# One block for branch merge, output projection and MLP: the projection's first operands made ready during the merge

## The chip, the cores and the metric

The kernel runs on one core of a Trainium2 chip. It is one launch that computes a whole decoder layer. The metric is the device time of that launch in microseconds (us). A core has five engines with their own instruction streams, which meet only at semaphores: TensorE (PE, the matmuls, with its weight loads shown as PEld), VectorE (DVE), ScalarE (ACT), GpSimd (POOL) and SyncE (SP, which here issues every DMA).

## The reference

The layer normalises its input, projects it, runs three token mixers beside each other (stick-breaking attention, an SSD, cross-attention into a memory), and joins them. The part around the change is the end of the mixer and the channel sub-layer:

```python
merged = (gates[:, :, 0] * (y_sb @ w_sb_out[layer])
          + gates[:, :, 1] * (y_ssd @ w_ssd_out[layer])
          + gates[:, :, 2] * (y_mem @ w_mem_out[layer]))
mix = merged @ w_o[layer]
h = h + rms_norm(mix, norm_mix_post[layer])

u = rms_norm(h, norm_mlp_pre[layer])
ff = jnp.square(jax.nn.relu(u @ w_up[layer])) @ w_down[layer]
h = h + rms_norm(ff, norm_mlp_post[layer])
```

All is float32, with 1024 tokens, a width of 1024 and a hidden width of 4096.

## The kernel before

Every float32 product is made of three fp32r matmuls: each operand is split into a rounded part (`hi`) and the rest (`lo`), and hi·hi, hi·lo and lo·hi are added in PSUM (`split3`). So each operand costs two elementwise instructions before TensorE may use it: a rounding, and a subtraction that gives the rest.

The program is a row of stages. Each opens a block of its own: the five engines run their parts, meet at a barrier when all are done, and go on to the next block. Two stages matter here.

`merge_branches` works in four parts of 16 slots each: the attention branch, two halves of the SSD branch, and the memory branch. A part makes eight output blocks of 128 features by 1024 tokens, numbered n = 0 to 31 over all parts; a block takes two slots (in the first four slots of a part two blocks run interleaved). For block n, TensorE adds 48 matmuls into one of two PSUM slots, VectorE multiplies them by the gate (`multiply`, line 1950, counted in `multiplied`), GpSimd adds the product to `merged` (`add`, line 1716, counted in `summed`), and GpSimd splits the weights of block n + 3 (lines 1707 and 1710). TensorE begins block n only when block n - 2 has been multiplied. ScalarE takes the sigmoid of each gate (line 1849). The branch outputs `y` of a part are loaded, rounded by ScalarE (line 1845) and subtracted by VectorE (line 1943); the last part's are all in place by its fourth slot. The order of work on each engine is written out slot by slot by functions such as `multiply_slot` and `split_slot`; a slot counts TensorE's work, and other engines run through their slot lists as their waits let them.

`mix_and_mlp` is the next block. `merged`, which lies in SBUF feature-major, is the stationary operand of the output projection: for a token tile t of 128 tokens and a feature block k, six matmuls (`products`, line 2205; two column halves of three) multiply it with 128 rows of `w_o`. The eight row blocks k of `w_o` are loaded by SyncE into three raw slots (line 2122), rounded by ScalarE (line 2310, counted in `o_hi`) and subtracted by VectorE (line 2385, counted in `o_split`). The token tiles of `merged` are rounded and subtracted likewise (lines 2306 and 2380, `m_hi` and `m_split`). TensorE takes token tiles 0 and 1 together, k by k, waiting for `o_split` at each k, and then tiles 2 to 7 one after the other:

```python
for k in range(KB):
    pe.wait_ge(o_split, k + 1)
    for t in range(2):
        if k == 0:
            pe.wait_ge(m_split, t + 1)
        last = products(t, k)
```

Behind a finished token tile stand the root of its mean square (ScalarE), the scaling and the residual sum with a tile of `x` (VectorE, `add_to_x`), the second normalisation (`normalize`), eight transposes on TensorE (`turn`, line 2214), and the split of the transposed tile for the MLP (`vh`, `vl`). Then 32 blocks of the up projection (line 2242) alternate with the down projection (line 2278) until the end.

Of the kernel before, what the change touches and what calls it, by code (L numbers as in the profile page):

```python
# [11 lines left out]

# [34 lines left out]
@contextmanager  # L47
def stage(nc):

    with nc.cleanup_on_exit(), ExitStack() as ctx:  # L50
        yield ctx

# [1463 lines left out]
def merge_branches(nc, w_out, proj, kv, y, squares, ssd_gain, merged, consts):  # L1516
# [10 lines left out]
    with stage(nc) as ctx:  # L1527
        def sb(n, shape, dt=F32):
            return ctx.enter_context(nc.sbuf_tensor(f"mg_{n}", shape, dt))

        def sem(n):
            return nc.alloc_semaphore(f"mg_{n}")

        def ps_(n, shape):
            return ctx.enter_context(nc.psum_tensor(f"mg_{n}", shape, F32))

        w_raw = sb("w", [P, W_RAW, D])
        w_hi, w_lo = sb("wh", [P, W_KEPT, KB, P], F32R), sb("wl", [P, W_KEPT, KB, P], F32R)
        raw = sb("raw", [P, RAW, S])
        yh, yl = sb("yh", [P, KB, S], F32R), sb("yl", [P, KB, S], F32R)  # L1540
        gate = sb("gate", [P, 2, S])
        ssq, rstd, gain = sb("ssq", [P, S]), sb("rstd", [P, 2, S]), sb("gain", [P, GROUPS * GB])
        qT, kT, vT = sb("qT", [P, DB, HALF]), sb("kT", [P, DB, M]), sb("vT", [P, DB, M])
        qh, ql = sb("qh", [P, DB, HALF], F32R), sb("ql", [P, DB, HALF], F32R)
        kh, kl = sb("kh", [P, DB, M], F32R), sb("kl", [P, DB, M], F32R)
        vh, vl = sb("vh", [P, MB, M], F32R), sb("vl", [P, MB, M], F32R)
        top, less, total, share = (sb(n, [P, 2]) for n in ("top", "less", "total", "share"))
        e, prob = sb("e", [P, M]), sb("prob", [P, M])
        pth, ptl = sb("pth", [P, MB, HALF], F32R), sb("ptl", [P, MB, HALF], F32R)
        y_tile = sb("y", [P, HALF])  # L1550
        ps, ps_s, ps_t = ps_("ps", [P, 2, S]), ps_("pss", [P, HALF]), ps_("pst", [P, HALF])
        ps_y, ps_n = ps_("psy", [P, HALF]), ps_("psn", [P, HALF])

        w_loaded, w_hi_done, w_split, w_used = [sem(f"wld{s}") for s in range(W_RAW)], sem("whi"), sem("wsplit"), sem("wused")
        y_loaded = [sem(f"yld{s}") for s in range(RAW)]
        y_normed, y_hi, y_split, block_used = (sem(n) for n in ("ynormed", "yhi", "ysplit", "bused"))
        gate_loaded, gate_done = [sem(f"gld{s}") for s in range(2)], sem("gdone")
        multiplied, summed = sem("mult"), sem("summed")
        gain_loaded, ssq_loaded, g_summed, g_rooted, g_inverted = (
            sem(n) for n in ("gain", "ssqld", "gsum", "groot", "ginv"))  # L1560
        q_loaded, q_hi, q_split, k_loaded, k_hi, k_split = (
            sem(n) for n in ("qld", "qhi", "qsplit", "kld", "khi", "ksplit"))
        v_loaded, v_turned, v_hi, v_split = (sem(n) for n in ("vld", "vturned", "vhi", "vsplit"))
        scores, topped, lessened, e_done, inverted, prob_done = (
            sem(n) for n in ("scores", "topped", "less", "e", "inverted", "prob"))
        turned, pt_hi, pt_split, y_mm, y_out = (sem(n) for n in ("turned", "pthi", "ptsplit", "ymm", "yout"))
        stored = sem("stored")

        def memory_step(slot):

            return divmod(slot - MA0, PERIOD) if MA0 <= slot < MA0 + UNITS * PERIOD + 2 else (None, None)

        def last_slot(n):

            return n // KB * PART + 3 if n % KB < 2 else 2 * n + 1

        def multiply_slot(n):

            return last_slot(n) if n % KB == 0 else last_slot(n) + 1

        def split_slot(kk):

            return kk // KB * PART - 1 + kk % KB // 2

        def is_normed(kk):

            return KB <= kk < 3 * KB

        def norm_slot(kk):

            k, begin = kk % KB, kk // KB * PART
            return begin - 6 + k if k < 4 else begin + (-1, 1, 1, 2)[k - 4]

        def sigmoid_slot(n):

            p, i = n // KB, n % KB // 2
            return p * PART + (2, 6, 9, 13)[i]

        def y_slot(kk):

            k, begin = kk % KB, kk // KB * PART
            return begin - PART + 5 + 2 * k if k < RAW else begin + (0, 0, 1)[k - RAW]

        block = ctx.enter_context(nc.Block())

        @block.sync
        def _(sp):
            def load_w(n):
                if n >= W_RAW:
                    sp.wait_ge(w_split, n - W_RAW + 1)  # L1610
                sp.dma_start(w_raw[:, n % W_RAW], w_out[n]).then_inc(w_loaded[n % W_RAW], 16)

            def load_y(kk):
                if kk >= RAW:
                    sp.wait_ge(y_split, kk - RAW + 1)
                if kk >= 3 * KB:
                    h, d = (kk - 3 * KB) // DB, kk % DB
                    sp.wait_ge(stored, 16 * (2 * (2 * h + 1) + d + 1))
                sp.dma_start(raw[:, kk % RAW], y[kk]).then_inc(y_loaded[kk % RAW], 16)

            def load_gate(n):
                if n >= 2:
                    if n - 2 < KB:
                        sp.wait_ge(multiplied, n - 1)
                    else:
                        sp.wait_ge(summed, n - 1 - KB)
                sp.dma_start(gate[:, n % 2], proj[G0 + gates_of[n // KB] * KB + n % KB]).then_inc(gate_loaded[n % 2], 16)

            def load_squares(g):
                if g:  # L1630
                    sp.wait_ge(g_summed, 2 * g)
                sp.dma_start(ssq[:], squares[g]).then_inc(ssq_loaded, 16)

            def load_q(u):
                h, half = u // 2, u % 2
                if u:
                    sp.wait_ge(q_split, u)
                src = proj[MQ0 + h * DB:MQ0 + (h + 1) * DB].rearrange("k p n -> p k n")[:, :, half * HALF:(half + 1) * HALF]
                sp.dma_start(qT[:], src).then_inc(q_loaded, 16)

            def load_k(h):
                if h:
                    sp.wait_ge(k_split, h)
                sp.dma_start(kT[:], kv[h * DB:(h + 1) * DB].rearrange("k p n -> p k n")).then_inc(k_loaded, 16)

            def load_v(h):
                if h:
                    sp.wait_ge(v_turned, h)
                sp.dma_start(vT[:], kv[KB + h * DB:KB + (h + 1) * DB].rearrange("k p n -> p k n")).then_inc(v_loaded, 16)

            def store_memory(u, d):
                h, half = u // 2, u % 2
                sp.wait_ge(y_out, 2 * u + d + 1)
                sp.dma_start(y[Y_MEM + h * DB + d][:, half * HALF:(half + 1) * HALF], y_tile[:]).then_inc(stored, 16)

            load_w(0)
            load_y(0)
            load_w(1)
            for kk in range(1, 5):
                load_y(kk)  # L1660
            load_gate(0)
            load_w(2)
            for kk in range(5, KB):
                load_y(kk)
            load_gate(1)
            load_k(0)
            load_q(0)
            load_v(0)
            sp.dma_start(gain[:], ssd_gain).then_inc(gain_loaded, 16)
            load_squares(0)  # L1670
            load_w(3)
            for slot in range(SLOTS):
                for u in range(UNITS):
                    for d in range(DB):
                        if slot == MA0 + PERIOD * (u + 1) + d + 1:
                            store_memory(u, d)
                for kk in range(KB, N):
                    if slot == y_slot(kk):
                        load_y(kk)
                for n in range(2, N):  # L1680
                    if slot == multiply_slot(n - 2) + 1:
                        load_gate(n)
                for n in range(4, N):
                    if slot == 2 * (n - 3) + 1:
                        load_w(n)
                for u in range(1, UNITS):
                    if slot == MA0 + PERIOD * (u - 1) + 1:
                        load_q(u)
# [10 lines left out]
        def _(pool):  # L1699
# [18 lines left out]
            for n in range(3):  # L1718
                split_w(n)
# [869 lines left out]
```

## Time and profile before

| what | us |
|---|---|
| three timed runs | 2849.68, 2852.52, 2852.73 |
| their median | 2852.52 |
| span of the profiled execution, first to last instruction | 2851.7 |
| TensorE busy in that span | 2723.9 (96%) |
| VectorE, GpSimd, ScalarE busy | 1502.1, 1438.5, 972.0 |

The profile states the span of the profiled execution and no separate time for it; what lies around the span is taken from the timed runs. The merge begins at about 1600 us of the span and the output projection at 2042 us; the up projection begins at 2137 us. The profile is read from the stretch around 2030 us outwards: first the busy time and the clock of that stretch, then the chain of waits through it, then the single instructions of each engine before and behind it.

### The profile page before, as it was taken

How to read it: one execution, taken by the hardware profiler on the slowest of the kernel's cores; microseconds unless marked ns; L12 is line 12 of the kernel's file. 1: busy time of each engine (PE TensorE's matmuls, PEld its weight loads, DVE VectorE, ACT ScalarE, POOL GpSimd, SP SyncE). 2: the span in 40 equal slices, each digit the busy share in tenths (PEclk: the TensorE clock that was granted, in tenths of full speed). 3: DMA queues.
4: the chain of work that ended last, by engine and by line, in shares of the span. 5: the costliest groups of instructions: out<-in, count | busy, mean ns of one | idle time of the engine just before them, and what ended most of it. 6: DMA issues, size and time to landing. Idle time of an engine off the chain costs nothing. (4 is left out here: it accounts for less than half of the span.)

```text
span 2851.7 us, 34579 instructions
## 1 busy us (share of the span) xinstructions
PE 2723.9 (96%) x13268; PEld 2268.3 (80%) x13268; DVE 1502.1 (53%) x1523; ACT 972.0 (34%) x1679; POOL 1438.5 (50%) x777
## 2 busy tenths in 40 slices
PE   6999979999999999799999699999899999999998
PEld 5888868888888888588888577788687888888886
DVE  5100036776677666588888566633265334334343
ACT  4100134444444444576766345432241101101002
POOL 2466435445444544388878534456116535435443
PEclk9999989999999999899999899999999999999999
DMA  3444244243424341567666534333222111111113
GB/s 126 153 166 150 104 114 124 89 137 93 126 89 126 104 126 45 150 197 208 191 203 183 211 140 155 141 135 124 104 111 89 52 38 60 45 45 59 37 48 115
DMA packets 169122, 335.96 MB, mean 118 GB/s; under 512 B 15489, under 2 KB 96001, under 8 KB 168961
## 3 DMA queue, kind: packets, MB, share of 16 engines
q1 hardware_dynamic: 168960, 333.76, 36.2%
q8 instruction: 108, 1.77, 0.3%
q14 instruction: 54, 0.43, 0.1%
HBM read 244.97 MB, written 88.74 MB: 117 GB/s over the span
## 5 line engine op out<-in xcount | busy, mean ns | idle before, releaser
L948 POOL TENSOR_TENSOR sb_beta<-sb_beta,sb_rest 128x128 f32<-128x128 f32 (+7 forms) x128 | 164.1, 1282 | 380.6 <-DVE sb_rest L1004 380.6
L786 PE MATMUL sb_psg<-uh,sb_wh 128*128 128x512 f32 x768 | 306.9, 400 | 12.9 <-POOL sb_wl L934 12.9
L786 PE MATMUL sb_psg<-uh,sb_wl 128*128 128x512 f32 x768 | 313.1, 408 | 0.0
L786 PE MATMUL sb_psg<-ul,sb_wh 128*128 128x512 f32 x768 | 306.7, 399 | 0.0
L2189 POOL TENSOR_TENSOR ff_mh<-ff_w,one 128x1024 fp32r<-128x1024 f32 x32 | 73.4, 2295 | 399.1 <-PE ff_ps L2242 305.2
L1004 DVE TENSOR_TENSOR_SCAN sb_rest<-sb_rest 128x128 f32<-128x128 f32 (+7 forms) x128 | 181.7, 1419 | 138.4 <-ACT sb_rest L896 137.6
L1738 PE MATMUL mg_ps<-mg_yh,mg_wh 128*128 128x512 f32 x512 | 207.7, 406 | 28.0 <-DVE mg_yl L1943 27.3
L2360 ACT ACTIVATE ff_sq<-ff_ps 128x1024 f32<-128x1024 f32 x32 | 32.9, 1028 | 519.2 <-PE ff_ps L2242 519.2
L2466 DVE TENSOR_TENSOR ff_total<-ff_ps,ff_total 128x1024 f32<-128x1024 f32 x112 | 137.0, 1223 | 133.1 <-PE ff_ps L2278 132.3
L1738 PE MATMUL mg_ps<-mg_yh,mg_wl 128*128 128x512 f32 x512 | 202.4, 395 | 0.0
L1738 PE MATMUL mg_ps<-mg_yl,mg_wh 128*128 128x512 f32 x512 | 202.0, 395 | 0.0
L2242 PE MATMUL ff_ps<-ff_vh,ff_mh 128*128 128x512 f32 x512 | 199.5, 390 | 0.9 <-DVE ff_vl L2417 0.9
L2278 PE MATMUL ff_ps<-ff_dnh,ff_fh 128*128 128x512 f32 x512 | 199.5, 390 | 0.0
L2278 PE MATMUL ff_ps<-ff_dnh,ff_fl 128*128 128x512 f32 x512 | 199.4, 389 | 0.0
L2242 PE MATMUL ff_ps<-ff_vl,ff_mh 128*128 128x512 f32 x512 | 199.3, 389 | 0.0
L2242 PE MATMUL ff_ps<-ff_vh,ff_ml 128*128 128x512 f32 x512 | 199.3, 389 | 0.0
L2278 PE MATMUL ff_ps<-ff_dnl,ff_fh 128*128 128x512 f32 x512 | 199.2, 389 | 0.0
L2450 DVE TENSOR_TENSOR ff_sq<-ff_sq 128x1024 f32<-128x1024 f32 x32 | 59.4, 1856 | 246.0 <-ACT ff_sq L2360 245.9
L786 PEld LDWEIGHTS sb_psg<-uh,sb_wh 128*128 128x128 f32 x768 | 145.7, 190 | 38.7 <-POOL sb_wl L934 13.3
L786 PEld LDWEIGHTS sb_psg<-ul,sb_wh 128*128 128x128 f32 x768 | 145.3, 189 | 31.6
L394 PE MATMUL fr_ps<-uh,fr_wh 128*128 128x512 f32 (+1 forms) x416 | 157.3, 378 | 13.3 <-DVE ul L553 13.3
L786 PEld LDWEIGHTS sb_psg<-uh,sb_wl 128*128 128x128 f32 x768 | 145.5, 189 | 27.4
(279 smaller groups left out, 7211.5 us busy)
## 6 DMA issues: line engine op xcount, KB each, us to landing
sb_w<-in_w_in SPq DMA_DIRECT2D x48, 512.0 KB, 5.1
scratch_proj<-sb_out SPq DMA_DIRECT2D x48, 512.0 KB, 3.0
sb_k<-scratch_qk SPq DMA_DIRECT2D x64, 256.0 KB, 6.3
ssd_arow<-scratch_decay SPq DMA_DIRECT2D x32, 512.0 KB, 5.4
mg_w<-in_w_branch SPq DMA_DIRECT2D x32, 512.0 KB, 4.3
mg_raw<-scratch_y SPq DMA_DIRECT2D x32, 512.0 KB, 5.0
mg_gate<-scratch_proj SPq DMA_DIRECT2D x32, 512.0 KB, 3.3
ff_w<-in_w_up SPq DMA_DIRECT2D x32, 512.0 KB, 3.4
```

The source lines that it names most:

```text
L394: last = nc.tensor.matmul(ps[:, b % 2, cols], l[:, s, k], r[:, k, cols], start=(k == 0 and j == 0), stop=(k == KB - 1 and j == 2))
L786: last = nc.tensor.matmul(ps_g[:, h], l[:, s, k], r[:, k, h * HALF:(h + 1) * HALF], start=(k == 0 and j == 0), stop=(k == KB - 1 and j == 2))
L948: nc.gpsimd.tensor_tensor(beta[:, i % 3, 0:cols], beta[:, i % 3, 0:cols], rest[:, i % 3, 0:cols], ALU.mult).then_inc(weighted, 1)
L1004: nc.vector.tensor_tensor_scan(kept, kept, kept, 1.0, ALU.mult, ALU.bypass).then_inc(scanned, 1)
L1738: last = nc.tensor.matmul(ps[:, s, cols], l[:, w, k], r[:, k, cols], start=(k == 0 and j == 0), stop=(k == KB - 1 and j == 2))
L2189: nc.gpsimd.tensor_tensor(hi, raw[:, slot], consts["one"][:].broadcast_to([P, D]), ALU.mult).then_inc(w_hi, 1)
L2242: last = nc.tensor.matmul(acc[:, UP_PS[b % 2], cols], l[:, up_slot(b), k], r[:, k, cols], start=(k == 0 and j == 0), stop=(k == KB - 1 and ...
L2278: last = nc.tensor.matmul(acc[:, DOWN_PS[n % 2], cols], l[:, b % KEPT, columns(t)], r[:, b % KEPT, cols], start=(b == of[0] and j == 0), s ...
L2360: nc.scalar.activation(square[:, b % 2], acc[:, UP_PS[b % 2]], ACT.Relu).then_inc(positive, 1)
L2450: nc.vector.tensor_tensor(square[:, b % 2], square[:, b % 2], square[:, b % 2], ALU.mult).then_inc(squared, 1)
L2466: nc.vector.tensor_tensor(total[:, t], acc[:, DOWN_PS[n % 2]], total[:, t], ALU.add).then_inc(added, 1)
```

## The change

The two stages become one block. Each function now returns its five engine programs, and `layer` opens one block in which an engine runs the merge's program and then, with no barrier between them, the projection's.

The merge's program calls three hooks of the projection slot by slot. SyncE loads `w_o` blocks 0 to 2 in slot 52 and 3 to 5 in slot 58. ScalarE rounds blocks 0 to 2 in slot 55 and block 3 in slot 60; VectorE subtracts them in slots 56 and 61. The token tiles 0 and 1 of `merged` are split in three pieces by feature blocks: k = 0 to 3, k = 4 to 6, and k = 7, each as soon as GpSimd has summed the blocks it holds (ScalarE slots 57 and 63, VectorE slots 58 and 64, the last piece behind the merge). Blocks 4 to 7 of `w_o` are split behind the merge. TensorE waits for the pieces at k = 0, 4 and 7.

The buffers of both stages share SBUF: the split `w_o` blocks 0 to 3 lie where the memory attention's buffers were, blocks 4 to 7 where the merge's `yh` was (so they wait for the merge's last matmul, `w_used` at 32), and the loads of gains and of `x` wait for that matmul and for the sum of block 31. The PSUM slots of the projection are renumbered to fit. No computation is added or left out; the first two token tiles are split by six instructions a kind in place of two.

```diff
...
+    wh = [dnh[:, k] for k in range(KEPT)] + [fh[:, k] for k in range(KEPT)]
+    wl = [dnl[:, k] for k in range(KEPT)] + [fl[:, k] for k in range(KEPT)]
...
+    FIRST, SECOND, THIRD = slice(0, 4), slice(4, 7), slice(7, 8)
+    M_PIECES = [(t, ks) for ks in (FIRST, SECOND, THIRD) for t in range(2)] + [(t, slice(0, KB)) for t in range(2, TB)]
+    M_AT = {(t, k): n for n, (t, ks) in enumerate(M_PIECES) for k in range(ks.start, ks.stop)}
...
+    def early_loads(sp, slot):
+        if slot == 52:
+            sp.wait_ge(merge.y_split, N_Y)
+            for k in range(3):
+                load_w(sp, k)
+        if slot == 58:
+            for k in range(3, 6):
+                load_w(sp, k)
...
-            for k in range(KB):
-                load_w(k)
...
+        for k in range(6, KB):
+            load_w(sp, k)
+        sp.wait_ge(merge.w_used, N_Y)
+        sp.wait_ge(merge.summed, N_Y - MERGED_LAST)
+        for dst_, src in ((gain, mix_gain), (gains[:], mlp_gain)):
...
-                    if k == 0:
-                        pe.wait_ge(m_split, t + 1)
+                if k in (FIRST.start, SECOND.start, THIRD.start):
+                    pe.wait_ge(m_split, M_AT[t, k] + 1)
...
+    def round_m(act, n):
+        t, ks = M_PIECES[n]
+        act.wait_ge(merge.summed, N_Y - 2 * KB + ks.stop)
...
+    def round_w(act, k):
         act.wait_ge(w_loaded[k % RAW], 16 * (k // RAW + 1))
+        if k >= KEPT:
+            act.wait_ge(merge.w_used, N_Y)
+        nc.scalar.activation(wh[k], raw[:, k % RAW], ACT.Copy).then_inc(o_hi, 1)
+
+    def early_rounds(act, slot):
+        if slot == 55:
+            for k in range(3):
+                round_w(act, k)
+        if slot == 57:
+            for n in range(0, 2):
+                round_m(act, n)
+        if slot == 60:
+            round_w(act, 3)
+        if slot == 63:
+            for n in range(2, 4):
+                round_m(act, n)
...
+    def early_rests(dve, slot):
+        if slot == 56:
+            for k in range(3):
+                rest_of_w(dve, k)
+        if slot == 58:
+            for n in range(0, 2):
+                rest_of_m(dve, n)
+        if slot == 61:
+            rest_of_w(dve, 3)
+        if slot == 64:
+            for n in range(2, 4):
+                rest_of_m(dve, n)
...
+            @block.vector
+            def _(dve):
+                merging.vector(dve, early)
+                mixing.vector(dve)
```

VectorE's order where the merge's last part meets the projection; `mg_gate` with L1950 (now L1969) is the gate product, `mg_yl` the rest of a branch output, `ff_ml` the rest of a piece of `merged`, `ff_wl` the rest of a `w_o` block. Before:

```order
L1943 TENSOR_TENSOR mg_yl<-mg_raw,mg_yh 128x1024 x6
L1950 TENSOR_TENSOR mg_gate<-mg_ps,mg_gate 128x1024 x8
L50 UNCONDITIONAL_BRANCH
L2376 UNCONDITIONAL_BRANCH
L2380 TENSOR_TENSOR ff_ml<-merged,ff_mh 128x1024
L2385 TENSOR_TENSOR ff_wl<-ff_w,ff_wh 128x1024
```

And now, where `ff_dnl` and `ff_fl` are the places of the rests of `w_o` blocks 0 to 3 and 4 to 7:

```order
L1962 TENSOR_TENSOR mg_yl<-mg_raw,mg_yh 128x1024 x6
L1969 TENSOR_TENSOR mg_gate<-mg_ps,mg_gate 128x1024 x3
L2428 TENSOR_TENSOR ff_dnl<-ff_w,ff_dnh 128x1024 x3
L1969 TENSOR_TENSOR mg_gate<-mg_ps,mg_gate 128x1024
L2423 TENSOR_TENSOR ff_ml<-merged,ff_mh 128x512 x2
L1969 TENSOR_TENSOR mg_gate<-mg_ps,mg_gate 128x1024 x2
L2428 TENSOR_TENSOR ff_dnl<-ff_w,ff_dnh 128x1024
L1969 TENSOR_TENSOR mg_gate<-mg_ps,mg_gate 128x1024
L2423 TENSOR_TENSOR ff_ml<-merged,ff_mh 128x384 x2
L1969 TENSOR_TENSOR mg_gate<-mg_ps,mg_gate 128x1024
L2428 TENSOR_TENSOR ff_fl<-ff_w,ff_fh 128x1024 x2
L2423 TENSOR_TENSOR ff_ml<-merged,ff_mh 128x128 x2
```

Eight subtractions moved in front of the last gate products, three of them directly in front of that of block 27, and the two branches at the block's end are gone.

SyncE's DMAs over the same place; `mg_gate` is a gate, `mg_w` a merge weight, `ff_w` a `w_o` block, `ff_total` now also the place of gain and `x`. Before:

```order
L1611 DMA mg_w<-in_w_branch 128x1024 x2
L1627 DMA mg_gate<-scratch_proj 128x1024 x2
L1611 DMA mg_w<-in_w_branch 128x1024
L1627 DMA mg_gate<-scratch_proj 128x1024 x2
L50 UNCONDITIONAL_BRANCH
L2117 UNCONDITIONAL_BRANCH
L2122 DMA ff_w<-in_w_o 128x1024 x8
L2150 DMA ff_gain<-in_norm_mix_post 128x1024
```

And now:

```order
L1632 DMA mg_w<-in_w_branch 128x1024 x2
L1648 DMA mg_gate<-scratch_proj 128x1024
L2138 DMA ff_w<-in_w_o 128x1024 x3
L1648 DMA mg_gate<-scratch_proj 128x1024
L1632 DMA mg_w<-in_w_branch 128x1024
L2138 DMA ff_w<-in_w_o 128x1024 x3
L1648 DMA mg_gate<-scratch_proj 128x1024 x2
L2138 DMA ff_w<-in_w_o 128x1024 x2
L2178 DMA ff_total<-in_norm_mix_post 128x1024
```

The first six weight loads moved in front of gate loads of the last part: three in front of the gate of block 27, three in front of those of blocks 30 and 31.

## Rows read from the trace of the kernel before

**Rows 1.** Busy time by stretch (us): engines with counts, granted clock, DMA share, GB/s.

```profile
1990.00:2010.00 20.00, 20.00 (x90) 16.57 (x89) 2.02 (x2) 2.12 (x2) 12.04 (x6) 1.00 0.23 79
2030.00:2042.00 12.00, 0.93 (x5) 0.43 (x3) 3.57 (x3) 3.26 (x4) 2.34 (x1) 0.71 0.34 132
2042.00:2060.00 18.00, 17.84 (x71) 14.53 (x72) 10.78 (x10) 7.94 (x8) 0.00 (x0) 0.91 0.77 258
2080.00:2137.00 57.00, 57.00 (x272) 47.34 (x271) 38.24 (x40) 23.75 (x40) 8.61 (x4) 1.00 0.28 109
2153.00:2400.00 247.00, 247.00 (x1089) 204.33 (x1090) 102.57 (x66) 27.21 (x26) 131.33 (x51) 1.00 0.16 52
```

**Rows 2.** Chain that ended last, in order of time: start us, us, what.

```profile
2035.92 0.06 issue
2035.98 3.79 DMA ff_w<-in_w_o
...
2039.80 1.06 ACT ff_wh L2310
...
2040.88 1.24 DVE ff_wl L2385
...
2042.16 34.72 PE ff_ps L2205 x144
2076.88 0.87 PE ff_ps L2214 x8
...
2147.39 0.76 DVE ff_u L2405
```

**Rows 3.** Timeline of PE at the boundary: start us, us, engine, line, operation.

```profile
2030.32 0.39 PE L1738 MATMUL mg_ps<-mg_yl,mg_wh 128*128 128x512 f32 x1
2030.54 0.39 PE L1738 MATMUL mg_ps<-mg_yh,mg_wl 128*128 128x512 f32 x1
2042.16 0.80 PE L2205 MATMUL ff_ps<-ff_wh,ff_mh 128*128 128x512 f32 x1 [11.23 <-DVE ff_wl L2385]
...
2046.04 0.39 PE L2205 MATMUL ff_ps<-ff_wl,ff_mh 128*128 128x512 f32 x1
```

**Rows 4.** Timeline of DVE, POOL, ACT and SP in the merge's last part.

```profile
1976.57 1.23 DVE L1950 TENSOR_TENSOR mg_gate<-mg_ps,mg_gate 128x1024 f32<-128x1024 f32 x1 [9.66 <-PE mg_ps L1738]
1987.45 1.22 DVE L1950 TENSOR_TENSOR mg_gate<-mg_ps,mg_gate 128x1024 f32<-128x1024 f32 x1 [9.65 <-PE mg_ps L1738]
...
2030.97 1.23 DVE L1950 TENSOR_TENSOR mg_gate<-mg_ps,mg_gate 128x1024 f32<-128x1024 f32 x1 [9.65 <-PE mg_ps L1738]
1978.01 2.39 POOL L1716 TENSOR_TENSOR merged<-merged,mg_gate 128x1024 f32<-128x1024 f32 x1
...
1988.75 2.39 POOL L1716 TENSOR_TENSOR merged<-merged,mg_gate 128x1024 f32<-128x1024 f32 x1 [4.02 <-DVE mg_gate L1950]
...
2032.27 2.34 POOL L1716 TENSOR_TENSOR merged<-merged,mg_gate 128x1024 f32<-128x1024 f32 x1 [8.49 <-DVE mg_gate L1950]
1994.40 1.06 ACT L1849 ACTIVATE mg_gate<-mg_gate 128x1024 f32<-128x1024 f32 x1 [9.69 <-DMA mg_gate<-scratch_proj]
1966.70 3.04 SPq L1627 DMA_DIRECT2D mg_gate<-scratch_proj  x2
```

**Rows 5.** The tile of raw `w_o` blocks: its DMAs' time to landing.

```profile
DMA to landing us min/median/max: 3.5/4.7/5.5
```

**Rows 6.** DVE and POOL side by side at the last part's start, same columns.

```profile
1939.61 2.36 DVE L1943 TENSOR_TENSOR mg_yl<-mg_raw,mg_yh 128x1024 fp32r<-128x1024 f32 x2 [7.47 <-ACT mg_yh L1845]
1944.36 10.73 DVE L1943 TENSOR_TENSOR mg_yl<-mg_raw,mg_yh 128x1024 fp32r<-128x1024 f32 x4
1944.52 3.31 POOL L1716 TENSOR_TENSOR merged<-merged,mg_gate 128x1024 f32<-128x1024 f32 x1 [5.58 <-DVE mg_gate L1950]
```

**Rows 7.** ACT and DVE from the first finished token tile on, same columns.

```profile
2064.56 1.03 ACT L2314 ACTIVATE ff_sq<-ff_ps 128x1024 f32<-128x1024 f32 x1 [6.98 <-PE ff_ps L2205]
2071.88 0.75 DVE L2405 TENSOR_SCALAR ff_u<-ff_tile,ff_mstats 128x1024 f32<-128x1024 f32 x1
```

More of the change, by code:

```diff
@@ L11 @@
 from contextlib import ExitStack, contextmanager
+from dataclasses import dataclass
+from typing import Any
 import concourse.bass as bass
@@ L51, in stage @@
         yield ctx
+@dataclass
+class Programs:
+    sync: Any
+    gpsimd: Any
+    tensor: Any
+    scalar: Any
+    vector: Any
+@dataclass
+class MergeSignals:
+    y_split: Any
+    w_used: Any
+    summed: Any
+@dataclass
+class EarlyMix:
+    loads: Any
+    rounds: Any
+    rests: Any
 def split3(hi, lo):
@@ new lines, in passes, with begin, two_blocks @@
+                    if n % KB == KB - 1 and h == 1 and k < KB - 1:
+                        last.then_inc(block_used, 1)
+            return last
+        def begin(n):
+            pe.wait_ge(w_split, n + 1)
+            if n >= 2:
+                pe.wait_ge(multiplied, n - 1)
+        def two_blocks(n, pair):
+            for m in (n, n + 1):
+                if pair == 0:
+                    begin(m)
+                last = passes(m, (2 * pair, 2 * pair + 1), range(2))
+                if pair == KB // 2 - 1:
+                    last.then_inc(w_used, 1)
@@ new lines, in score @@
+        def score(u, j):
+            c = u * STEPS + j
+            pe.wait_ge(q_split, u + 1)
+            pe.wait_ge(k_split, u // 2 + 1)
+            if c:
+                pe.wait_ge(e_done, c)
+            for d in range(DB):
+                for x, (l, r) in enumerate(split3((qh, kh), (ql, kl))):
+                    last = nc.tensor.matmul(ps_s[:, 0:M], l[:, d, j * P:(j + 1) * P], r[:, d],
+                                            start=(d == 0 and x == 0), stop=(d == DB - 1 and x == 2))
+            last.then_inc(scores, 1)
@@ new lines, in turn, with turn_values @@
+        def turn(u, j):
+            c = u * STEPS + j
+            pe.wait_ge(prob_done, c + 1)
+            if c:
+                pe.wait_ge(pt_split, c)
+            for m in range(MB):
+                last = nc.tensor.transpose(ps_t[:, m * P:(m + 1) * P], prob[:, m * P:(m + 1) * P], consts["ident"][:])
+            last.then_inc(turned, 1)
+        def turn_values(h):
+            pe.wait_ge(v_loaded, 16 * (h + 1))
+            if h:
+                pe.wait_ge(y_out, 4 * h)
+            for m in range(MB):
+                for d in range(DB):
+                    last = nc.tensor.transpose(ps_y[:, m * M + d * P:m * M + (d + 1) * P], vT[:, d, m * P:(m + 1) * P],
+                                               consts["ident"][:])
+            last.then_inc(v_turned, 1)
@@ new lines, in weigh_values @@
+        def weigh_values(u, d):
+            pe.wait_ge(pt_split, STEPS * (u + 1))
+            pe.wait_ge(v_split, u // 2 + 1)
+            if 2 * u + d:
+                pe.wait_ge(y_out, 2 * u + d)
+            for m in range(MB):
+                for x, (l, r) in enumerate(split3((vh, pth), (vl, ptl))):
+                    last = nc.tensor.matmul(ps_y[:], l[:, m, d * P:(d + 1) * P], r[:, m],
+                                            start=(m == 0 and x == 0), stop=(m == MB - 1 and x == 2))
+            last.then_inc(y_mm, 1)
@@ new lines, in sum_squares @@
+        def sum_squares(g, half):
+            pe.wait_ge(ssq_loaded, 16 * (g + 1))
+            if 2 * g + half:
+                pe.wait_ge(g_rooted, 2 * g + half)
+            nc.tensor.matmul(ps_n[:], consts["ones"][:], ssq[:, half * HALF:(half + 1) * HALF],
+                             start=True, stop=True).then_inc(g_summed, 1)
+        for slot in range(SLOTS):
+            u, j = memory_step(slot)
+            if u is not None:
+                if u and j < 2:
+                    weigh_values(u - 1, j)
+                if u < UNITS:
+                    if j:
+                        turn(u, j - 1)
+                    if j < STEPS:
+                        score(u, j)
+                    if j == 3 and u % 2 == 0:
+                        turn_values(u // 2)
+            for g in range(GROUPS):
+                if slot in (STAT_AT[g], STAT_AT[g] + 1):
+                    sum_squares(g, slot - STAT_AT[g])
+            p, i = divmod(slot, PART)
+            if i < 4:
+                two_blocks(p * KB, i)
+            else:
+                n, h = slot // 2, slot % 2
+                if h == 0:
+                    begin(n)
+                last = passes(n, range(KB), (h,))
+                if h:
+                    last.then_inc(w_used, 1)
```

1601 lines of the change are left out of this document (761 added, 840 removed).

## The prediction

> **What bounds the kernel now.** I first read the busy time by stretch around the place that the change touches, since the whole-kernel share (TensorE busy 96%) says nothing of one place. TensorE is busy all through each stretch but those of the boundary: 20.00 of 20.00 us before 2010, 57.00 of 57.00 from 2080, 247.00 of 247.00 from 2153 at a granted clock of 1.00; but 0.93 of 12.00 us between 2030 and 2042, at a mean clock of 0.71, and from 2042 to 2060 the clock is still at 0.91 on average [rows 1]. So TensorE is the bound before and behind this hole, and the hole is time of the kernel.
>
> The chain of waits tells what fills it. Nothing of the next stage starts before 2035.98; then a load of `w_o` takes 3.79 us, its rounding 1.06, its subtraction 1.24, and TensorE runs from 2042.16 for 34.72 us without another wait in the chain [rows 2]. The reader is to see two things: the first 5 us are the tail of the merge (gate product, sum) and the barrier, and the other 6 a serial preparation that nothing overlaps.
>
> TensorE's timeline gives the exact edges. The last merge matmuls start at 2030.32 and 2030.54, 0.22 to 0.23 apart, so the next would have started at 2030.77. The first of the projection starts at 2042.16, and the eleventh at 2046.04 [rows 3].
>
> **The change part by part.** *The hole.* If the projection's first operands lie ready, its first matmul follows at 2030.77 and not at 2042.16: 11.39 us.
>
> *The slow restart.* From 2042.16 to the eleventh matmul are 3.88 us for ten intervals. Later in the stage 144 matmuls with the slow start take 34.72 us [rows 2]; without it, 134 intervals take 34.72 − 3.88 = 30.84, that is 0.230 each at most (my finer reading of the single starts is 0.228), and ten would take 2.28. TensorE had been idle for 11.23 us before, and the granted clock in that stretch is the lower of its two levels (1.2 of 2.4 GHz) for part of the time. Without the idle time I expect no drop: 3.88 − 2.28 = 1.60 us. The sum is 12.99 us, provided that TensorE then waits for nothing new. That is what the rest of this part has to show.
>
> *Early loads.* A block of the merge lasts 10.88 us (gate products at 1976.57 and 1987.45), a slot 5.44. Slot 52's loads are issued behind the gate of block 26, at about 1967.1; the two gate issues that stood there took 3.04 us with the wait between them [rows 4]. Their wait on the branch outputs is met by then, because the last of those subtractions stand on VectorE in front of the gate products that this gate load waits behind. They land in 3.5 to 5.5 us, measured when several were issued together [rows 5], so the third by about 1973.5; the gate of block 27 behind them has until about 1985.
>
> *Early splits of `w_o`.* ScalarE needs 3 × 1.06 us, ending before 1980. VectorE takes three subtractions between the gate products of blocks 26 and 27, that is after 1977.8. A subtraction takes 2.36/2 = 1.18 us alone; beside GpSimd's work it took 10.73/4 = 2.68, and GpSimd's own instruction 3.31 where it takes 2.39 otherwise [rows 4, 6]. GpSimd is at work there (sum at 1978.01, then a weight split), so between 3.5 and 8.0 us; I take the upper one, since the nearest row is the contended one: done at 1985.8, ahead of the gate product at 1987.45. Were that product late, the block that needs its PSUM slot begins at about 1998.3, one block later; the cover is 10.9 us. The Trainium skill, page "SBUF — State Buffer", section "Who interferes with whom", states that a VectorE instruction with two SBUF inputs and a GpSimd instruction that reads SBUF exclude each other for a whole instruction. By that rule the two queues would run one after the other and the gate product would come about half a microsecond late; the rows agree that both engines lengthen, and TensorE feels neither.
>
> *Early pieces of `merged`.* Blocks 24 to 27 are summed at 1988.75 + 2.39 = 1991.1; ScalarE is behind its sigmoid until 1995.5 [rows 4]. Half-size roundings and subtractions were not seen; between nothing and a full-size 1.06 and 2.68 each, they end between 1995.5 and 2003, and are needed at 2030.77. The second pieces wait for the sum of block 30, one block before the sum at 2032.27, so about 2023.8; two roundings and two subtractions at full-size prices end by 2031.3, at the 384/1024 share by about 2026. They stand in front of the last gate product (2030.97): nearest to the smaller size, so no delay; at full size 0.3 us on a product that TensorE no longer waits for. Block 3 of `w_o` is split about 2012.
>
> *Behind the merge.* TensorE needs 12 matmuls × 0.228 = 2.74 us for a k, so it asks for k = 4 at 2041.7, k = 5 at 2044.5, k = 6 at 2047.2, k = 7 at 2049.9 and token tile 2 at 2052.7. Offer: blocks 4 and 5 are rounded from 2030.95 to 2033.1; subtracted behind the last gate product (to 2032.2) beside GpSimd's sum, 2 × 2.68 at most, by 2037.6. The third pieces wait for that sum (2034.6, with the lengthening 2035.6) and cost under 1 us each pair. Block 6 has landed long before; its split ends by 2040. Block 7's load waits for the subtraction of block 4 (2034.9), lands by 2040.4 and is split by 2042.7: 7.2 us early. Tile 2's piece follows by 2045. Gain and `x`, five loads, are issued about 2036; at 5.5 us for the last of a few, and twice that as a bound, they land by 2047 to 2051; the first sum with `x` comes about 3 us behind the first finished token tile at 2051.3.
>
> *Behind that.* The order is the same as before on every engine. The first token tile's chain runs from 2064.56 to the normalised tile at 2072.6 [rows 7], and the transposes that need it start at 2076.88 [rows 2]: 4.2 us of room that moves along. The later stop, where the last transposes wait for the normalisation of tile 7 (2147.39, rows 2), depends on TensorE's pace only and moves along too; the change neither shortens nor lengthens it.
>
> **The sum.** 2851.7 − 12.99 = 2838.7 us of span. The median of the timed runs is 0.8 us above the span; I take that as what lies around it: 2839.5 us.
>
> **The rivals.** *One late operand (chance 0.08).* The work behind the merge is a single file through VectorE, and contention or a slow load could spend its 7.2 us. For: the load of block 7 hangs on a subtraction. Against: all ends above are already taken at their slow values. If it is late by 3 to 6 us, TensorE waits that long and may restart at the lower clock for part of 1.6 us: 2842.5 to 2847, about 2844.5.
>
> *The preparation is not early (0.04).* Were the first operands to wait for something that ends with the merge, the serial 6.1 us of load, rounding and subtraction [rows 2] would start at 2030.9 instead of 2035.98 and only 5.1 us would go: 2847.4, no change within the 0.2% (5.7 us) that a measurement of this kernel can tell. Against: no wait of blocks 0 to 3 is on such an event.
>
> *VectorE's single file holds the merge up (0.03).* Three subtractions now stand in front of the gate product of block 27, waiting for loads. If those came so late that the product ends after 1998.3, TensorE stops there, us for us. It starts to cost at a landing of about 1990, 23 us behind the issue, and the kernel is slower than before only 13 us later; the slowest landing seen was 5.5 us [rows 5]. If it did happen through two such stops of some 12 us it would be about 2863.
>
> **How the numbers follow.** The forecast, all 13 us gained, has 0.85. Its own spread is 3.05 us over three runs before, so 2836 to 2842. The range adds the middle of the late operand: 2836 to 2844; about 0.1 is left above and a few hundredths below. Faster by over 0.2% means below 2846.8: 0.85 and nearly all of the 0.08, 0.93. Within 0.2%: 0.04. Slower: 0.03.
>
> **What would show it.** Right: in the new trace TensorE's idle time in front of the first projection matmul is under 0.1 us, the stretch around it has a clock of 1.00, and that matmul takes 0.39 and not 0.80 us; the gate product of block 27 does not move against TensorE's slots; waits at k = 4 to 7 are absent; the stop at tile 7 stays as long as it was. Wrong: an idle time of TensorE for a rest of `w_o` or a piece of `merged`, a merge block that begins late, or a first-tile chain that now ends behind TensorE's tile 2.

## The result, and the profile after

| | before | after |
|---|---|---|
| median of the runs, us | 2853.27 (20 runs) | 2857.36 (20 runs) |
| ratio after to before | | 1.0012, 95% interval 1.0007 to 1.0018 |
| span of the profiled execution, us | 2851.7 | 2856.8 |

The change makes the kernel slower by about 4 us (by the interval 2 to 5). One of the 20 runs before, of 3082.29 us, was slow and is left out of the ratio. The forecast was 2839.5 us, with a chance of 0.93 for faster; a difference this small counts there as no change (within 0.2%), which had 0.04. The boundary did what the prediction said. The loss is somewhere else.

The chain of waits of the changed kernel (start us, us, what), from the merge's last part to the first MLP blocks. L1758 is the merge, L2231 the output projection, L2268 the up and L2304 the down projection:

```profile
1955.43 75.81 PE mg_ps L1758 x333
...
2031.25 32.93 PE ff_ps L2231 x144
...
2140.34 33.67 PE ff_ps L2268 x144
2174.01 22.40 PE ff_ps L2304 x96
2196.41 22.26 PE ff_ps L2268 x96
```

Merge and projection follow each other on TensorE with nothing between them: the load, the rounding and the subtraction of [rows 2] are gone from the chain, and the 144 matmuls take 32.93 us in place of 34.72. The long run of the up projection starts at 2140.34, where the one before stood at 2152.96: 12.62 us earlier. The last two rows are the surprise. Here is the same place of the chain before, a stretch of which the prediction read only the busy time and the clock:

```profile
2152.96 32.94 PE ff_ps L2242 x144
2185.90 21.80 PE ff_ps L2278 x96
2207.70 21.77 PE ff_ps L2242 x96
```

Ninety-six matmuls took 21.77 to 21.80 us and now take 22.26 to 22.40, without a wait in either. There are 16 groups of each kind in the MLP: 16 × 0.60 + 16 × 0.50 = 17.6 us. The spans give the same: from the start of the 144 to the end are 2851.7 − 2152.96 = 698.74 us before and 2856.8 − 2140.34 = 716.46 after, 17.72 more. And −12.62 + 17.72 = +5.10, which is the whole difference of the spans.

The windows of the changed kernel, columns as in [rows 1]:

```profile
2031.00:2049.00 18.00, 18.00 (x81) 14.79 (x80) 9.62 (x8) 5.37 (x7) 3.33 (x1) 1.00 0.42 146
2140.30:2387.30 247.00, 246.96 (x1062) 199.29 (x1063) 94.74 (x64) 26.10 (x25) 125.44 (x49) 1.00 0.16 52
```

The reader is to see that TensorE is busy all the time and its granted clock is 1.00 (the 2.4 GHz level) in the MLP, before as after, and that yet 1062 matmuls fit into 247 us where there were 1089 [rows 1]. A busy share cannot show such a loss: the engine is "busy" with slower matmuls. The groups of TensorE's instructions can (busy us, mean ns of one, idle before):

```profile
L2304 PE MATMUL ff_ps<-ff_dnh,ff_fh 128*128 128x512 f32 x512 | 202.3, 395 | 0.0
...
L2268 PE MATMUL ff_ps<-ff_vh,ff_mh 128*128 128x512 f32 x512 | 201.9, 394 | 0.9 <-DVE ff_vl L2475 0.9
```

And of the kernel before, where matmuls of the same shape in the attention stage (L786) and in the merge (L1738) stand beside that of the up projection:

```profile
L786 PE MATMUL sb_psg<-uh,sb_wl 128*128 128x512 f32 x768 | 313.1, 408 | 0.0
...
L1738 PE MATMUL mg_ps<-mg_yh,mg_wh 128*128 128x512 f32 x512 | 207.7, 406 | 28.0 <-DVE mg_yl L1943 27.3 <-issue 0.7
...
L2242 PE MATMUL ff_ps<-ff_vh,ff_mh 128*128 128x512 f32 x512 | 199.5, 390 | 0.9 <-DVE ff_vl L2417 0.9
```

Before the change the page already held one shape at 390, 406 and 408 ns. A mean takes in the single slow matmuls of a group. The durations of one in ns, as minimum/median/maximum, tell more:

```profile
L786 PE MATMUL sb_psg<-uh,sb_wl x768: 387/396/628, 376.4 to 1147.1; 128*128 128x512 f32 x192
...
L1738 PE MATMUL mg_ps<-mg_yh,mg_wh x512: 387/389/799, 1599.8 to 2030.1; 128*128 128x512 f32 x171
```

The medians are 396 ns in the attention stage and 389 in the merge, as in the up projection. That was the hint; the means alone put the merge on the wrong side of it.

TensorE's timeline at the boundary answers to [rows 3], with 0.23 us from the last merge matmul to the first of the projection, and 0.39 us for that one:

```profile
2030.86 0.39 PE L1758 MATMUL mg_ps<-mg_yh,mg_wl 128*128 128x512 f32 x1
2031.09 0.39 PE L2231 MATMUL ff_ps<-ff_dnh,ff_mh 128*128 128x512 f32 x1
```

VectorE's, from the gate product of block 26 to the last pieces, answers to [rows 4]:

```profile
1976.88 1.23 DVE L1969 TENSOR_TENSOR mg_gate<-mg_ps,mg_gate 128x1024 f32<-128x1024 f32 x1 [9.66 <-PE mg_ps L1758]
1978.03 7.58 DVE L2428 TENSOR_TENSOR ff_dnl<-ff_w,ff_dnh 128x1024 fp32r<-128x1024 f32 x3
1987.77 1.23 DVE L1969 TENSOR_TENSOR mg_gate<-mg_ps,mg_gate 128x1024 f32<-128x1024 f32 x1 [2.15 <-PE mg_ps L1758]
1996.59 1.29 DVE L2423 TENSOR_TENSOR ff_ml<-merged,ff_mh 128x512 fp32r<-128x512 f32 x2 [7.60 <-ACT ff_mh L2332]
...
2024.68 1.03 DVE L2423 TENSOR_TENSOR ff_ml<-merged,ff_mh 128x384 fp32r<-128x384 f32 x2 [3.05 <-ACT ff_mh L2332]
...
2032.44 4.56 DVE L2428 TENSOR_TENSOR ff_fl<-ff_w,ff_fh 128x1024 fp32r<-128x1024 f32 x2
...
2037.44 2.36 DVE L2428 TENSOR_TENSOR ff_fl<-ff_w,ff_fh 128x1024 fp32r<-128x1024 f32 x2
```

### The profile page after: what moved, and what is told of

Same layout as the page of the kernel before. It is cut to its first block and busy times, and to the rows that moved or that the text cites. A ratio compares the mean times of both kernels' runs of the same rounds, so it can differ in the third digit from the quotient of the medians.

```text
span 2856.8 us, 34575 instructions
## 1 busy us (share of the span) xinstructions
PE 2742.9 (96%) x13268; PEld 2271.5 (80%) x13268; DVE 1495.8 (52%) x1527; ACT 972.2 (34%) x1683; POOL 1442.3 (50%) x777
## 5 line engine op out<-in xcount | busy, mean ns | idle before, releaser
L1758 PE MATMUL mg_ps<-mg_yh,mg_wh 128*128 128x512 f32 x512 | 207.4, 405 | 28.1 <-DVE mg_yl L1962 27.4
L2268 PE MATMUL ff_ps<-ff_vh,ff_mh 128*128 128x512 f32 x512 | 201.9, 394 | 0.9 <-DVE ff_vl L2475 0.9
L2304 PE MATMUL ff_ps<-ff_dnh,ff_fh 128*128 128x512 f32 x512 | 202.3, 395 | 0.0
L2304 PE MATMUL ff_ps<-ff_dnh,ff_fl 128*128 128x512 f32 x512 | 202.3, 395 | 0.0
L2304 PE MATMUL ff_ps<-ff_dnl,ff_fh 128*128 128x512 f32 x512 | 202.3, 395 | 0.0
L1758 PE MATMUL mg_ps<-mg_yl,mg_wh 128*128 128x512 f32 x512 | 202.2, 395 | 0.0
L1758 PE MATMUL mg_ps<-mg_yh,mg_wl 128*128 128x512 f32 x512 | 201.9, 394 | 0.0
L2268 PE MATMUL ff_ps<-ff_vh,ff_ml 128*128 128x512 f32 x512 | 201.8, 394 | 0.0
L2268 PE MATMUL ff_ps<-ff_vl,ff_mh 128*128 128x512 f32 x512 | 201.5, 394 | 0.0
```

Source lines behind the costliest of these rows:

```text
L1758: last = nc.tensor.matmul(ps[:, s, cols], l[:, w, k], r[:, k, cols], start=(k == 0 and j == 0), stop=(k == KB - 1 and j == 2))
L2268: last = nc.tensor.matmul(acc[:, UP_PS[b % 2], cols], l[:, up_slot(b), k], r[:, k, cols], start=(k == 0 and j == 0), stop=(k == KB - 1 and ...
L2304: last = nc.tensor.matmul(acc[:, DOWN_PS[n % 2], cols], l[:, b % KEPT, columns(t)], r[:, b % KEPT, cols], start=(b == of[0] and j == 0), s ...
```

## The experiments

What did the change alter for a matmul of the MLP? Its shape, its type, its count and its order are the same. What differs is where its operands lie in SBUF. The MLP's buffers are multiples of 1024 bytes per partition, except three small tensors: `gains` (32 bytes), `mstats` (192) and `stats` (96). Before, they lie behind `vh`, `vl`, `mh`, `ml` and ahead of `dnh`, `dnl`, `fh`, `fl`; now they lie behind `vh`, `mh`, `ml`, `dnh`, `dnl` and ahead of `vl`, `fh`, `fl`. Their sum is 320 = 256 + 64 bytes. So before, the moving and the stationary operand of every MLP matmul began at the same byte modulo 256 (both 192 in the up, both 0 in the down projection), and now the down projection multiplies a moving `dnh` or `dnl` at 192 with a stationary `fh` or `fl` at 0, and the up projection has a moving `vl` at 0 against `mh` at 192. (In the profile's operand pairs the moving one stands first.) In the merge before, both begin at 192; in the attention's projection the weights begin 32 bytes behind the moving `uh` and `ul`. The theory: the offset between the two operands sets the pace. Its rivals: the far ends of SBUF at which they lie, or the new program itself (one block, other PSUM slots, other code).

**`aligned`: the three small tensors behind the large ones, in the changed kernel.**

```diff
-    gains = sb("gains", [P, KB])
-    m_stats, stats = sb("mstats", [P, 6, TB]), sb("stats", [P, 3, TB])
     vl = sb("vl", [P, KB, S], F32R)
     fh, fl = sb("fh", [P, KEPT, S], F32R), sb("fl", [P, KEPT, S], F32R)
     square = sb("sq", [P, 2, S])
     total = sb("total", [P, TB, D])
+    gains = sb("gains", [P, KB])
+    m_stats, stats = sb("mstats", [P, 6, TB]), sb("stats", [P, 3, TB])
```

> The changed kernel with three small tensors (gains, two of statistics, 320 bytes a partition) allocated behind all others, so that vl, fh, fl, square and total lie 320 bytes lower and every operand of the MLP's matmuls has the same address modulo 512 bytes (192). Buffers stay where they were otherwise. Theory A (offset): the MLP's matmuls became slower because vl, fh and fl lie at another offset modulo some hundred bytes than vh, mh, ml, dnh, dnl. Then groups of 96 MLP matmuls go back from 22.26 to 22.40 us to 21.77 to 21.80, and the time to 2853.3 - 13 = 2840 us. Theory B (place): they became slower because of which far regions of SBUF the two operands lie in. Then 22.3 to 22.4 stays and the time is about 2857. Theory C (program): it is the joined block, the pause that TensorE no longer has, or the renumbered PSUM. Then as B, 2857.

Measured: 2839.14 us (2834.93 to 2840.86), the kernel before, measured beside it, 2856.14; ratio 0.9941, interval 0.9927 to 0.9955. Its chain:

```profile
2030.40 32.69 PE ff_ps L2231 x144
...
2138.72 32.94 PE ff_ps L2268 x144
2171.65 21.76 PE ff_ps L2304 x96
2193.41 21.76 PE ff_ps L2268 x96
```

Three allocations in another order, no instruction changed: the groups are back at 21.76 us. The new program and its places far out in SBUF (shifted by 320 bytes) are still there, so neither of them is the cause.

**`layout_alone`: the kernel before, with two blocks and its own order of work, but the changed kernel's places in SBUF for the second stage.**

```diff
-        vh, vl = sb("vh", [P, KB, S], F32R), sb("vl", [P, KB, S], F32R)
+        vh = sb("vh", [P, KB, S], F32R)
...
+        dnh, dnl = sb("dnh", [P, KEPT, D], F32R), sb("dnl", [P, KEPT, D], F32R)
         gains = sb("gains", [P, KB])
+        m_stats, stats = sb("mstats", [P, 6, TB]), sb("stats", [P, 3, TB])
+        vl = sb("vl", [P, KB, S], F32R)
+        fh, fl = sb("fh", [P, KEPT, S], F32R), sb("fl", [P, KEPT, S], F32R)
...
```

> The kernel before, two blocks, its order and its PSUM numbers, with only the changed kernel's SBUF layout of the second stage (wh and wl as slices of dnh, dnl, fh, fl; tile, gain, u and the turned tile as slices of total; gains and statistics in front of vl). Theories A and B: the hole of 11.2 us stays, groups of 96 MLP matmuls take 22.26 to 22.40 us, some 17 us more over 3072 matmuls, about 2870 us. Theory C: groups at 21.8 us and 2853 us.

Measured: 2868.66 us (2868.12 to 2870.45), ratio 1.0047, interval 1.0035 to 1.006. Its chain, with the projection as late as in [rows 2] and still slow at its start:

```profile
2040.34 35.14 PE ff_ps L2203 x144
...
2152.48 33.67 PE ff_ps L2240 x144
2186.15 22.40 PE ff_ps L2276 x96
2208.55 22.27 PE ff_ps L2240 x96
```

The layout by itself makes the groups as long as in the changed kernel, to 0.01 us. The four kernels are the two edits, each with and without the other; spans in us:

| | old layout or `aligned` | changed layout | layout costs |
|---|---|---|---|
| work as before | 2851.7 | 2868.6 (`layout_alone`) | 16.9 |
| work as changed | 2837.1 (`aligned`) | 2856.8 (after) | 19.7 |
| work saves | 14.6 | 11.8 | |

These are spans of single executions, and stages that no edit touched differ by some us between them. Counted from the start of the merge's last matmul to the end, the four are 821.2, 839.6, 807.1 and 825.9 us, in the table's order: the layout costs 18.4 and 18.8 us, the work saves 14.1 and 13.7. The medians beside the kernel before say the same more coarsely: `aligned` is 17.0 us faster (13 to 21 by its interval), `layout_alone` 12.5 us slower (10 to 17).

**`offsets`: matmuls alone, 96 for each pair of buffers.** The kernel leaves out the rest of the layer. Eight stationary and eight moving buffers, `a` to `h`, lie 0, 64, 128, ... 448 bytes behind a multiple of 512. A line of 96 uses one stationary and one moving buffer, or takes two offsets in a pattern of three, as `split3` does:

```python
nc.tensor.matmul(ps[...], st["bbb"[i % 3]][:, i // 3 % 8 * P:(i // 3 % 8 + 1) * P], mv["aaa"[i % 3]][...], ...)
```

> Only matmuls: 23 lines of 96 fp32r matmuls of 128x128 by 128x512, each with a new stationary tile, no other engine at work meanwhile; the rest of the computation is left out and the output is x. Stationary and moving tensors lie at offsets a to h = 0, 64, ... 448 bytes modulo 512; lines differ only in which offsets are used, and three mix two offsets within three matmuls as hi and lo do. Theory A: lines with equal offsets take 21.8 us, those with unequal ones 22.2 to 22.4 or more, and the line at which it starts tells the granularity. Theories B and C: all lines take 21.8 us.

Measured in one run, in the chain (L97 to L101 are the stationary offsets 0, 64, 128, 192, 256 against a moving one at 0; L105 to L107 the moving offsets 64, 128, 192 against a stationary one at 0; L112 both at 192; L113 a stationary one at 192 with moving ones at 192, 0, 192 in turn; L117 both at 0, both at 192, both at 0 in turn):

```profile
53.72 21.76 PE ps L97 x96
75.48 22.40 PE ps L98 x96
97.88 22.31 PE ps L99 x96
120.19 21.98 PE ps L100 x96
142.17 21.77 PE ps L101 x96
...
230.63 21.99 PE ps L105 x96
252.61 22.30 PE ps L106 x96
274.92 22.41 PE ps L107 x96
...
385.83 21.79 PE ps L112 x96
407.62 22.27 PE ps L113 x96
...
496.06 22.19 PE ps L117 x96
```

Where all 96 matmuls have the same two offsets, the pace depends on the stationary operand's offset minus the moving one's, modulo 256: 0 costs nothing (both at 192 is as fast as both at 0), 64 costs 0.64 us per 96 (6.7 ns each), 128 costs 0.55, 192 costs 0.22. It has a sign: a moving operand 64 further on reads as 192 (21.99), one 192 further on as 64 (22.41). The two patterns of the changed kernel come out as they do there: the down projection has a difference of 0 − 192, that is 64 (22.40), the up projection the 192/0/192 pattern (22.27). No other engine is at work during these lines, so none is needed for the loss. L117 bounds the rule: there each matmul's own two operands have a difference of 0, and the line still takes 0.42 us more than L101. Taking turns between buffers costs nothing by itself (`aligned` does it at 21.76 us), so the offsets of a matmul's neighbours count too.

**`shift128`: the changed kernel with 128 bytes of filler ahead of `vl`**, which makes the down projection's difference 192.

```diff
     m_stats, stats = sb("mstats", [P, 6, TB]), sb("stats", [P, 3, TB])
+    fit = sb("fit", [P, 32])
     vl = sb("vl", [P, KB, S], F32R)
```

> The changed kernel with 128 bytes more in front of vl, so that vl, fh, fl lie at 128 modulo 256 instead of 0, against 192 of the others. Theory A in the form that the run of matmuls alone gave (cost by the stationary address minus the moving one, modulo 256: 0 -> 21.76, 64 -> 22.40, 128 -> 22.31, 192 -> 21.98 us per 96): the down projection has 128 - 192 = 192 modulo 256, so its groups fall from 22.40 to 21.98 us; the up projection (0, 64, 0 over three matmuls) stays between 21.8 and 22.4. Rival (any unequal offset costs the same, or the far place decides): the down projection stays at 22.3 to 22.4.

Measured: 2842.12 us in its one run, beside 2853.91 for the kernel before. Its chain:

```profile
2168.10 21.98 PE ff_ps L2305 x96
2190.09 21.99 PE ff_ps L2269 x96
```

Down is as the table above has it for 192. The up group is a mixture in which one matmul of three has a difference of 64, and loses less (0.22) than the mixture with one of 192 does (0.50), although 64 alone costs three times what 192 does. So, as in L117, the loss of a mixture is not the sum over its matmuls' own differences; this I can't explain.

**`offsets_fine`: the same with smaller steps, and with 256 moving columns.**

```python
nc.tensor.matmul(ps[...], st[:, 4 + i % 7 * P:4 + (i % 7 + 1) * P], mv[...], ...)  # 16 B
```

> Matmuls alone again, 96 a line, the output is x and the rest of the computation is left out: the stationary tiles start 0, 4, 16, 32, 48, 64, 96, 128, 160, 192, 224, 240, 252 bytes behind a multiple of 256, the moving tiles on one; then 0, 64, 128, 192 again with 256 moving columns. Theory A: 64, 128, 192 repeat 22.40, 22.31, 21.98 us, and the other differences show whether the cost comes in steps of 64 bytes or follows each byte; with 256 columns the loss per matmul is about the same 2 to 7 ns if it belongs to the switch of weights, and about half if it belongs to the columns.

Measured in one run, stationary offsets of 0, 4, 16 (L92 to L94), 192 and 240 bytes (L101, L103) with 512 columns, then 0 and 64 bytes with 256 columns (L105, L106):

```profile
40.16 21.77 PE ps L92 x96
61.92 22.31 PE ps L93 x96
84.24 22.40 PE ps L94 x96
...
241.00 21.99 PE ps L101 x96
...
285.38 21.76 PE ps L103 x96
...
328.90 11.51 PE ps L105 x96
340.41 11.31 PE ps L106 x96
```

Four bytes of difference already cost 0.54 us per 96, and all of 16 to 224 that were run between 0.2 and 0.7; of the differences run only 0, 240 and 252 are free. With 256 columns the order turns round: equal starts are the slowest (11.51 us, against 11.31, 11.40 and 11.31 at 64, 128 and 192). So the loss I had expected there, in part or whole, is a miss.

**`aligned_all`: `aligned`, with fillers that bring the projections of the attention and of the SSD stage to a difference of 0 too.**

```diff
+        fit = sb("fit", [P, 56])
...
-        drow, tables = sb("drow", [P, GROUPS * GB]), sb("tables", [P, 3, TB, SSD_HEADS])
+        drow, fit = sb("drow", [P, GROUPS * GB]), sb("fit", [P, 48])
+        tables = sb("tables", [P, 3, TB, SSD_HEADS])
```

> The kernel with the small tensors moved behind (2839 us, all MLP operands at 192 modulo 256), and in two earlier stages a filler behind an odd-sized tensor (224 bytes in the attention stage, 192 bytes in the SSD stage) so that their projections' stationary weights also lie at 192 modulo 256 like the moving uh and ul. Theory A: the attention stage's projection (2304 matmuls at 232 to 236 ns apart, difference 32) and the SSD stage's (1152 at 233, difference 64) fall to 227, some 14 and 7 us, of which what lies behind other waits is lost: 2818 to 2828 us. Rival (those stages wait for other engines and hide it, or other work makes them slow): 2837 to 2839 us.

Measured: 2832.57 us (2827.92 to 2837.41), ratio 0.9926, interval 0.9913 to 0.994. It beats both kernels; its interval overlaps that of `aligned`, so the median alone does not say that the fillers add to it. The gain expected over `aligned` was larger (2818 to 2828 us). Two of its groups:

```profile
L812 PE MATMUL sb_psg<-uh,sb_wl x768: 387/393/628, 374.5 to 1140.1; 128*128 128x512 f32 x192
...
L1299 PE MATMUL ssd_psg<-uh,sg_wh 128*128 128x512 f32 x384 | 154.0, 401 | 8.7 <-ACT ssd_out L1340 7.8 <-POOL sg_wl L1408 0.9
```

In `aligned` the first has a median of 396 ns and runs from 375.0 to 1145.9, the second 156.4 us (407 ns) with 3.9 us of idle time. So the attention's matmuls did get faster: first to last they take 765.6 us, against 770.6 to 772.1 in the seven other profiles. That is some 5 us of the 14 expected, and why not more is open (they stand mixed with others of 128 columns, and no run tells whether that is the reason). The SSD stage gave nothing: its matmuls won 2.4 us in this group and TensorE waits 4.8 us longer, mostly for ScalarE.

**`joined_late`, with `aligned` again beside it: `aligned`, still one block, but with all the projection's loads, roundings and remainders behind the merge in each engine's order.**

```diff
+            nothing = EarlyMix(*[lambda engine, slot: None] * 3)
...
-                merging.vector(dve, early)
+                merging.vector(dve, nothing)
+                for slot in range(65):
+                    early.rests(dve, slot)
```

(SyncE and ScalarE likewise.)

> The kernel 'aligned' (the changed kernel with its three small tensors moved behind the large ones) with the early interleave taken out: branch merge, projection and MLP stay one block, but loads, roundings and remainders of the projection all stand behind the whole merge in each engine's order. This tells apart how much of the saved hole at the end of the merge the joining gives by itself, and how much the splitting into pieces. Theory A (both count): SyncE and ScalarE have no long queue there and run ahead, so the weights are loaded and rounded while TensorE still merges; VectorE gets to the weights' remainders only behind its last gate product, near 2032 us, and needs some 5 to 6 us for three weight remainders and two of the activations: TensorE stands idle 6 to 7 us before the first projection matmul, with a restart of up to 1.6 us at a lower clock, and the time is 6 to 9 us above 'aligned' of the same call (about 2838 if it is as in the earlier call, so 2844 to 2847). Rival B (joining alone is enough): idle under 1 us, time equal to 'aligned' within 1.5 us. Rival C (the early order is needed for everything): idle near the 11.2 us of the kernel before, time 12 to 13 us above 'aligned'. In all of them the groups of 96 MLP matmuls take 21.76 us, since the placement is that of 'aligned'.

> The kernel 'aligned' once more, on the chip of joined_late, as its partner. Expected: a ratio to the kernel before of 0.992 to 0.996, as in its first call (0.9941), with groups of 96 MLP matmuls of 21.76 us. If the offset of the operands were not the cause and the first call had met a favourable chip, the ratio here would be near that of the changed kernel, 1.001.

Measured: `joined_late` 2848.09 us, ratio 0.9981, interval 0.9972 to 0.999; `aligned` again 2839.29 us, ratio 0.9951, interval 0.9937 to 0.9964. The difference is 8.8 us. The chain of `joined_late`:

```profile
2029.34 1.23 DVE mg_gate L1969
2030.56 5.54 DVE ff_dnl L2428 x3
2036.11 0.61 DVE ff_ml L2423
...
2036.86 34.36 PE ff_ps L2231 x144
```

No load and no rounding is in it: ScalarE and SyncE had run ahead by themselves, as their waits allow. VectorE had its last gate product to do first, and then the three remainders, beside GpSimd's sum, took 5.54 us. TensorE stood idle for 7.6 us, a little more than the 6 to 7 expected, and its 144 matmuls took 34.36 us in place of 32.69, the slow restart. So joining alone saves some 4 of the 11.4 us of the hole; the early place of VectorE's subtractions saves the rest, and the restart with it. That holds for this order, in which three subtractions stand ahead of the first piece; one ahead of it was not run. The profiled run of `aligned` again reached the projection 6.7 us later than the first one (2037.13 against 2030.40), for a reason ahead of the merge's end that I did not follow; from there on the two agree (span 2844.2, 807.1 us, against 806.7).

## Why the prediction was wrong, point by point

*The hole.* Right. The first projection matmul stands at 2031.09 in place of 2042.16: 11.07 us, where 11.39 was said; the merge itself ended 0.32 us later, and the gap between its last matmul and the projection's first shrank from 11.62 to 0.23 us, by those 11.39.

*The slow restart.* Right. The 144 matmuls are 1.79 us shorter (1.60 said), the first takes 0.39 us, and the clock of 2031 to 2049 is 1.00 and not 0.91.

*The cover.* Right, and every price was inside its bounds. Three subtractions beside GpSimd took 7.58 us (3.5 to 8.0), ended at 1985.6 (1985.8), and block 27's gate product keeps its distance: 1987.77 − 1976.88 = 10.89 us, with VectorE idle for 2.15 us ahead of it. The first pieces ended at 1997.9 (by 2003), the second at 2025.7 (about 2026), the last weight block at 2039.8 (2042.7). TensorE shows no wait for any of them. By the rule of the Trainium skill, page "SBUF — State Buffer", section "Who interferes with whom", I had estimated the gate product half a microsecond late; it was not late. (The cover named as 10.9 us is 9.7, since the product's own 1.2 us come off it; nothing hung on that.)

*The stop at tile 7.* Right: TensorE's waits there are 2.0 and 0.9 us in both kernels.

*What failed* is the step "Behind that": "The order is the same as before on every engine." That is so, and the conclusion drawn from it, that all behind the boundary only moves along, was wrong. The new places of the buffers were in the diff, and I gave them neither a price nor a rival, as if only their reuse (the waits on the merge's last matmul) could matter. Shown: they cost 17.7 us in the MLP, more than the 12.6 that was won. With the term taken out (`aligned`), the kernel is 17.0 and 15.7 us faster than the kernel before, with intervals of 13 to 21 and 10 to 18 us; 13 was said. That its median, 2839.14 us, lies 0.4 us from the 2839.5 of the prediction is luck: the kernel before measured beside it was 3.6 us slower than the one the prediction started from. The sum also took 0.8 us for what lies around the span, the median of three runs less the span of one profiled execution; within one run of the changed kernel it is 1.8 us (2858.58 and 2856.8).

*The range and the chances.* All three rivals were about waits. None let TensorE run without a wait and yet slower, though the kernel before had the same shape of matmul at medians of 389 and 396 ns, and that difference was never asked about. So the chances of 0.93 and 0.85 priced only what a wait could spoil.

## What to carry to other kernels

When a change moves buffers, compare the durations of the same instruction before and after, not only waits and busy shares: a busy engine at full clock can still be 2 to 3% slower. Where fp32r matmuls of 512 columns set the time, let all operands of the stream begin at the same byte modulo 256, by placing small tensors behind the large ones; with 256 columns this did not help. And when one shape of matmul has two median durations and no wait explains it, ask where the operands lie; a difference of means can come from slow matmuls behind a wait.

## What the runs showed of the hardware

- 96 matmuls of 128x512 fp32r, with a new stationary tile for each, take 21.76 us (227 ns each) when all stationary and all moving operands have the same byte offset modulo 256, and up to 22.48 us (234 ns, at a difference of 96) when they don't. In steps of 64 the period is 256 bytes, and the sign counts. A line whose pairs agree but alternate between 0 and 192 takes 22.19. At 256 columns equal starts are the slowest of the four run (11.51 us; the others 11.31 to 11.40).
- The Trainium skill, page "SBUF — State Buffer", section "Who interferes with whom", gives TensorE two independent read ports, one for each operand, and has it wait for nobody. The first half doesn't tell what the runs show: with no other engine at work, the pace depends on where one operand starts relative to the other. Whether the two reads meet, or what else in the chip does it, no run here shows.
- The same lies behind a small thing in the kernel before: its output projection has the weights at 0 and `merged` at 192, a difference of 192, and with the places of `aligned` 48 of its matmuls in mid-stage take 10.90 us in place of 10.99.
